# MLP input made from the new residual, its second half turned behind the MLP's first weight tile

**Trace summary.** One profiled execution on the slowest core, in us unless ns is written; L12 is line 12 of the kernel. 1 busy time (PEld: TensorE's weight loads), 2 busy tenths in 40 slices (PEclk: granted clock), 3 DMA queues, 4 the chain that ended last, 5 costly groups with the idle time before them and its releaser, 6 DMA issues. The chain is left out here.

```text
span 773.2 us, 10051 instructions; the slowest of 8 cores (770.1 to 773.2 us)
## 1 busy us (share of the span) xinstructions
PE 735.5 (95%) x3713; PEld 604.2 (78%) x3713; DVE 622.5 (81%) x807; ACT 419.0 (54%) x601; POOL 194.2 (25%) x271
## 2 busy tenths in 40 slices
PE   6999999999999999999999999998799999799997
PEld 6998878888887888878888666885677777578885
DVE  4657988779799787997878977787787878789886
ACT  5644265544425345253452565865576666477874
POOL 1000303308143181431814584300111120000000
PEclk9999999999999999999999999999999999999999
DMA  7825221322313212152132267649123318889990
GB/s 216 195 98 162 82 71 39 86 79 55 97 34 96 88 55 89 42 146 93 55 89 41 61 201 198 228 123 291 49 88 130 137 58 245 270 236 334 332 321 28
DMA packets 29584, 103.22 MB, mean 133 GB/s; under 512 B 4064, under 2 KB 4448, under 8 KB 29408
## 3 DMA queue, kind: packets, MB, share of 16 engines
q1 hardware_dynamic: 28368, 99.43, 41.1%
q0 software_dynamic: 1024, 3.15, 2.1%
q10 hardware_dynamic: 144, 0.00, 0.0%
HBM read 100.99 MB, written 1.57 MB: 133 GB/s over the span
## 5 line engine op out<-in xcount | busy, mean ns | idle before, releaser
L204 DVE TENSOR_TENSOR w_lo<-w_raw,w_hi 128x1024 fp32r<-128x1024 f32 (+1 forms) x116 | 147.3, 1302 | 57.4 <-ACT w_hi L199 56.9
L214 PE MATMUL proj<-hT,w_hi 128*128 128x512 f32 x384 | 156.8, 408 | 0.0
L215 PE MATMUL proj<-hT,w_hi 128*128 128x512 f32 x384 | 151.6, 395 | 0.0
L216 PE MATMUL proj<-hT,w_lo 128*128 128x512 f32 x384 | 151.1, 393 | 0.0
L199 ACT ACTIVATE w_hi<-w_raw 128x1024 fp32r<-128x1024 f32 (+1 forms) x116 | 117.6, 1046 | 59.0 <-PE proj L216 43.1
L786 DVE SCALAR_TENSOR_TENSOR conv_sum<-conv_in,vec,conv_sum 128x1024 f32<-128x1024 f32 x96 | 128.9, 1343 | 3.4
L214 PEld LDWEIGHTS proj<-hT,w_hi 128*128 128x128 f32 x384 | 72.2, 188 | 17.6 <-issue 1.7
L215 PEld LDWEIGHTS proj<-hT,w_hi 128*128 128x128 f32 x384 | 72.3, 188 | 17.2 <-issue 1.7
L216 PEld LDWEIGHTS proj<-hT,w_lo 128*128 128x128 f32 x384 | 72.2, 188 | 16.7
L574 POOL TENSOR_TENSOR conv_in<-conv_in,vec 128x14 f32<-128x14 f32 x48 | 12.1, 252 | 267.0 <-ACT conv_in L681 266.9
L735 ACT ACTIVATE conv_sum<-conv_sum 128x1024 f32<-128x1024 f32 x24 | 25.5, 1061 | 73.1 <-DVE conv_sum L786 72.9
(11 more groups left out here) (385 smaller groups left out, 1737.3 us busy)
## 6 DMA issues: line engine op xcount, KB each, us to landing
w_raw<-in_stream SPq DMA_DIRECT2D x120, 512.0 KB, 5.6
w_raw_ahead<-in_stream SPq DMA_DIRECT2D x49, 512.0 KB, 8.2
n_x<-in_x SPq DMA_DIRECT2D x8, 512.0 KB, 8.6
group_rows<-in_rows POOLq DMA_DIRECT2D x8, 256.0 KB, 4.4
w_raw<-in_stream SPq DMA_DIRECT2D x4, 352.0 KB, 9.7
scratch_y<-y_off POOLq DMA_DIRECT2D x8, 128.0 KB, 3.0
probs<-scratch_y SPq DMA_DIRECT2D x1, 1024.0 KB, 9.6
tail_post_row<-in_rows SPq DMA_DIRECT2D x2, 512.0 KB, 13.4
```

Source lines behind the costliest of these rows:

```text
L204: self.nc.vector.tensor_tensor(self.lo_of(n)[:, cs], self.raw_of(n)[:, cs], self.hi_of(n)[:, cs].bitcast(F32), ALU.subtract).then_inc(self ...
L214: pe.matmul(out, a[0], b[0], start=start, stop=False)
L215: pe.matmul(out, a[0], b[1], start=False, stop=False)
L216: return pe.matmul(out, a[1], b[0], start=False, stop=stop)
```

**Old kernel.**

| what | value |
|---|---|
| time, median of 3 executions | 774.24 us (772.93 to 774.5) |
| the profiled execution's own time | 774.97 us |
| its span, slowest core (all: 770.1 to 773.2) | 773.2 us |
| TensorE matmuls busy | 735.5 us (95%) |
| VectorE busy | 622.5 us (81%) |
| ScalarE busy | 419.0 us (54%) |
| TensorE busy from 660 to 673 us | 10.07 of 13 us |
| TensorE busy from 673 to 682 us | 6.54 of 9 us |
| TensorE busy from 700 to 720 us | 20.00 of 20 us |
| DMA share from 673 to 682 us, from 700 to 720 us | 0.20, 1.00 |

**Computes.**

```python
def rms_norm(x, w):
    y = x * lax.rsqrt(jnp.mean(x * x, axis=-1, keepdims=True) + EPS)
    return y * w
...
# y_ssm, y_mla: outputs of the two branches, (1, 1024, 1024)
mixed = (g_ssm * y_ssm + g_mla * y_mla) @ w_out           # 1024 x 1024
x = x + rms_norm(mixed, norm_mix_post)

hm = rms_norm(x, norm_mlp_pre)
ff = jnp.square(jax.nn.relu(hm @ w_up)) @ w_down          # 1024 x 4096, 4096 x 1024
x = x + rms_norm(ff, norm_mlp_post)
```

**Modification.** Before, the MLP's input is made without the residual: x times the MLP's row, and the MLP's row times the norm's row, are made ahead (`mixed_x`, and `pre_row` in place), w_out's result is multiplied by the latter product (`mixed_w`), and one operation joins them with the inverse root. The residual is made apart, later. After, each half of the residual is made first (w_out's result by `post_row`, by the inverse root, plus x), and the MLP's input is that half times `pre_row`. The two products of rows and the two of `mixed_w` are gone. TensorE turns the first half, multiplies the MLP's first tile, and turns the second half behind it. The order of the splits and squares on ScalarE and VectorE follows. The squares of the first two norms go to a buffer of their own instead of `mixed`. The spare matmuls that TensorE runs in the wait are 12 instead of 9.

```diff
-        mixed_x, mixed_w = ff[1], ff[0]
+        squares = ff[1]
...
             def square(n, h, source):
-                nc.scalar.activation(junk[:, half_columns(h)], source[:, half_columns(h)], ACT.Square, scale=ROOT_OF_WIDTH,
+                to = junk if n == 2 else squares
+                nc.scalar.activation(to[:, half_columns(h)], source[:, half_columns(h)], ACT.Square, scale=ROOT_OF_WIDTH,
                                      accum_out=stat[:, n, h:h + 1]).then_inc(squared, 1)
...
                     rooting(0)
-                    split(HM)
-                    for h in range(2):
-                        act.wait_ge(x1_done, h + 1)
-                        square(1, h, x)
+                    act.wait_ge(x1_done, 1)
+                    square(1, 0, x)
+                    split(HM, (0,))
+                    act.wait_ge(x1_done, 2)
+                    square(1, 1, x)
+                    split(HM, (1,))
                     rooting(1)
...
                 if n == after_tile(T_FF - 1):
-                    dve.wait_ge(mixed_x_done, 2)
-                    weigh(0, 0, pre_row, mixed_w, mixed_w_done)
+                    dve.wait_ge(row_in, 32)
+                    dve.wait_ge(x_in, 16)
                     weigh(0, 0, post_row)
                 w.split_lo(dve, n)
-                if n == T_OUT + KT - 2:
-                    dve.wait_ge(row_in, 32)
-                    dve.wait_ge(x_in, 16)
-                    nc.vector.tensor_tensor(mixed_x[:], x[:], pre_row[:], ALU.mult).then_inc(mixed_x_done, 1)
-                    dve.wait_ge(mixed_x_done, 1)
-                    nc.vector.tensor_tensor(pre_row[:], pre_row[:], post_row[:], ALU.mult).then_inc(mixed_x_done, 1)
...
                     for h in range(2):
                         cs = half_columns(h)
                         if h:
-                            weigh(0, 1, pre_row, mixed_w, mixed_w_done)
-                        dve.wait_ge(mixed_w_done, h + 1)
-                        nc.vector.scalar_tensor_tensor(out=mixed[:, cs], in0=mixed_w[:, cs], scalar=root[:, 0:1], in1=mixed_x[:, cs],
-                                                       op0=ALU.mult, op1=ALU.add).then_inc(hm_done, 1)
-                    split(HM)
-                    weigh(0, 1, post_row)
-                    dve.wait_ge(weighted_done, 2)
-                    for h in range(2):
-                        cs = half_columns(h)
+                            weigh(0, 1, post_row)
+                        dve.wait_ge(weighted_done, h + 1)
                         nc.vector.scalar_tensor_tensor(out=x[:, cs], in0=weighted[:, cs], scalar=root[:, 0:1], in1=x[:, cs],
                                                        op0=ALU.mult, op1=ALU.add).then_inc(x1_done, 1)
+                        dve.wait_ge(x1_done, h + 1)
+                        if h:
+                            split(HM, (0,))
+                        nc.vector.tensor_tensor(mixed[:, cs], x[:, cs], pre_row[:, cs], ALU.mult).then_inc(hm_done, 1)
+                    split(HM, (1,))
                     mean(1)
                     inverse(1)
...
                     if n == T_OUT:
                         turn(MIX, mixed, mixed_done, (1, 2), (1,))
+                    if n == T_FF:
+                        turn(HM, mixed, hm_done, (1, 2), (1,))
...
-            for _ in range(9):
+            for _ in range(12):
                 pe.matmul(acc[1][:, 0:HALF], attT[0][:, 0, :], attT[0][:, 0:HK, :], start=True, stop=True)
-            turn(HM, mixed, hm_done, (1, 2))
+            turn(HM, mixed, hm_done, (1, 2), (0,))
```

More of the change, by code:

```diff
@@ L1758, in stage_tail @@
         x1_done, hm_done = sem("x1_done"), sem("mlp_in_done")
-        half_done, mixed_x_done, mixed_w_done = sem("product_half_done"), sem("x_times_mlp_row"), sem("weighted_times_mlp_row")
+        half_done = sem("product_half_done")
         squared, mean_done, rooted, rstd_done = sem("tail_squared"), sem("tail_means"), sem("tail_roots"), sem("tail_rstds")
@@ L1888, in mix, with weigh @@
                 nc.vector.tensor_tensor(mixed[:, cs], mixed[:, cs], partial[:, cs], ALU.add).then_inc(mixed_done, 1)
-            def weigh(n, h, row, to=weighted, done=weighted_done):
+            def weigh(n, h, row):
                 cs = half_columns(h)
                 dve.wait_ge(squared, 2 * n + h + 1)
-                nc.vector.tensor_tensor(to[:, cs], acc[2][:, cs], row[:, cs], ALU.mult).then_inc(done, 1)
+                nc.vector.tensor_tensor(weighted[:, cs], acc[2][:, cs], row[:, cs], ALU.mult).then_inc(weighted_done, 1)
             for n in range(T_MLA + HL + 4, T_END):
                 if n == after_tile(T_FF - 1):
-                    dve.wait_ge(mixed_x_done, 2)
-                    weigh(0, 0, pre_row, mixed_w, mixed_w_done)
+                    dve.wait_ge(row_in, 32)
+                    dve.wait_ge(x_in, 16)
                     weigh(0, 0, post_row)
                 w.split_lo(dve, n)
-                if n == T_OUT + KT - 2:
-                    dve.wait_ge(row_in, 32)
-                    dve.wait_ge(x_in, 16)
-                    nc.vector.tensor_tensor(mixed_x[:], x[:], pre_row[:], ALU.mult).then_inc(mixed_x_done, 1)
-                    dve.wait_ge(mixed_x_done, 1)
-                    nc.vector.tensor_tensor(pre_row[:], pre_row[:], post_row[:], ALU.mult).then_inc(mixed_x_done, 1)
                 if n == T_OUT:
```

**Outcome.** Faster: a run takes 0.54% less time than it did.

The changed kernel is faster: its time is 0.9946 of the time before, with a 95% interval of 0.993 to 0.9963. On 774.24 us that is 770.1 us, 4.2 us less (2.9 to 5.4). The median of 16 executions is 771.23 us; beside them the kernel before had 778.93 us, a median raised by disturbed executions, which the ratio leaves out.

What follows compares the result with a forecast made beforehand. The prediction took TensorE's waiting for VectorE's queue, not multiplying, as the bound. Gains of 3.7 us to the inverse root, minus 0.25, plus 0.2 for the second low clock, make 3.65 us less: 770.6 us, range 768.8 to 772.6.

Steps and rivals of the forecast that it cites:

- main term: Up to the first norm's inverse root: dropping both row products shortens the wait and lifts the clock, together about 3.7 us.
- The wait at w_out's last tile: TensorE's wait for that tile's low part shrinks from 2.57 us to about 0.2 us; that half ends 2.4 us earlier.
- The low clock behind it: Behind w_out's last-tile wait: clock 0.87 over 13 us, some 1.7 us lost, expected to go with the wait.
- The prediction took off something: Ahead of the inverse root: the mean queues behind a weight tile's low part, eating part of the lead; no separate size.
- The MLP's first matmul 0.8 us later: Behind the inverse root: residual and its product with the row replace one 0.75 us operation, so this matmul comes 0.8 us later.
- The MLP's fourth tile 0.25 us later, relative to the root: Turning the second half later postpones the second norm's root; the tile's high part comes at 7.6 instead of 7.35 us.
- the net of the stretch behind the root: Behind the inverse root: 0.25 us lost at the fourth tile, 0.2 us gained as a chance of a better clock.
- the 0.2 us for the second low stretch: Behind the fourth tile's wait, shrinking to about 1.4 us: half a chance of part of a loss up to 1.1 us.
- The rival that the prediction named: Behind the first turn: a new 1.5 us TensorE gap brings a third, longer low-clock stretch, 776 us; chance of slower 0.03.

**Why the prediction was right in its main term and missed behind the norm.**

The main cause of the gain is the removal of two products of rows, 1.23 us each, from VectorE's queue ahead of the low part of w_out's last tile. TensorE waited 2.57 us for that low part, 2.4 us of it because of them, and this idle time brought on a stretch at low clock (1.2 instead of 2.4 GHz, 0.43 instead of 0.23 us per matmul) that cost 1.56 us more on seven of eight cores. The proof goes both ways. With those two products alone put back into the changed kernel, it took 1.0002 of the time before (0.9985 to 1.002): nothing was left of the 4.2 us. With them alone taken out of the kernel before, it took 0.9959 of it (0.9941 to 0.9977), 3.2 of the 4.2 us; the stage from w_out's first matmul to the kernel's last one, in the mean of the cores, became 3.6 of its 4.25 us shorter.

The whole sum, in the mean of the cores: 4.25 us are 2.3 us without any low clock (114.2 - 111.9), and 1.4 us for a first low stretch that is gone on seven of eight cores, 1.0 us for a second one, behind the norm, that is gone on five of eight, less 0.4 us for a third one that is new on three of eight. The first 2.3 us are measured against the kernel before with spare matmuls in both of its long waits.

- **The wait at w_out's last tile.** The prediction said that it would shrink from 2.57 us to 0.2 us: it measures 0.17 us. Right.
- **The low clock behind it.** Forecast: it goes with the wait, for the most part, and the inverse root of the first norm ("the root") comes 3.7 us sooner. Measured: 3.95 us on seven cores and 2.4 us on the one that had no low clock before, 3.76 us in the mean. That the idle time was the cause is shown by ten spare matmuls in the wait of the kernel before: the wait stayed, and the root came at 16.84 us on all eight cores instead of 18.4 us on seven. The prediction took off something because the mean would queue behind a tile's low part; it did so, but that low part ended just as the mean became ready (665.00 and 664.98 us), so it cost nothing. The queue does cost 0.53 us where both of the old products of w_out's left half are kept: with only the two row products taken out of the kernel before, the root came 14.98 us behind w_out's first matmul instead of 14.45 us.
- **The MLP's first matmul 0.8 us later.** The forecast was that the residual and its product with the row cost this much where one operation stood. It comes 3.96 us behind the root instead of 3.17 us, 0.79 us later. Right.
- **The MLP's fourth tile 0.25 us later, relative to the root.** The count was 7.6 us from the first operation with the inverse root to this tile's high part, where 7.35 us stood before; it measures 7.39 us. Without a low clock the tile starts at 10.02 us instead of 9.97 us, 0.05 us later: the sign was right, the size five times too large. Turning the second half behind the first tile does postpone the second norm's root: with both halves turned ahead of that tile, this root came 0.9 us sooner, and so did the fourth tile on the two cores without a low clock.
- **The step that missed: the net of the stretch behind the root.** The prediction made it -0.05 us (0.25 us lost, 0.2 us gained as a chance of a better clock). Measured in the mean of the cores is a gain of 0.49 us (88.37 - 87.40 = 0.97 us gained, 10.45 - 9.97 = 0.48 us lost). The mis-sized term is the 0.2 us for the second low stretch: it measures 0.97 us. The prediction read that stretch from one core's mean clock between 673 and 682 us, put it at 1.1 us at most, and gave the removal a small chance. In fact it cost 1.56 us on five of eight cores (on that core it ran on to 682.9 us, past the end of the window), and behind the shorter wait (1.23 instead of 2.46 us) it was on none. With both long waits of the kernel before filled by spare matmuls, it was on none either. Against this stands the third low stretch of the next point, which the sum had at nothing and which took 0.43 us.
- **The rival that the prediction named came true in part.** A third low stretch behind the new wait of 1.57 us did appear, on three of eight cores. It cost them 1.0 to 1.3 us and not enough to make the kernel slower. With six spare matmuls in that wait, none of eight cores had it, in the one execution measured.

The predicted 770.6 us stands beside 770.1 us from the ratio, a forecast gain of 3.65 us beside 4.2 us. The stretch behind the root, 0.5 us better than forecast in the mean, is nearly all of the difference. That the two sums lie so close is partly luck: behind the root a gain five times the forecast one met a loss twice the forecast one.

One part of the change was not tried apart: the spare matmuls in the wait for the root, 12 instead of 9. The products put back alone, with the 12 in place, undid the gain, so they are not its main cause; what they do for the clock behind the norm is not shown.

Two pages bear on the durations. The Trainium skill, page "VectorE: DVE Perf Modes", section "The TRN2 errata — SBUF-src ops pay a fixed extra latency per instruction", gives (N + 151) / 0.96 ns for tensor_tensor in fp32; for N = 1024 this makes an estimate of 1.224 us. The trace agrees, with 1.22 and 1.23 us for the two products of rows. The Trainium skill, page "TensorE: Matmul & The Clock Gate", section "Wait — 56ns, not 53.3ns?", gives 426.7 ns from start to start for 512 columns at 1.2 GHz and 215.7 ns at 2.4 GHz; the traces agree at the low clock with 0.43 us, and at the full one have 0.22 to 0.24 us, so there the measurement decides.

**What to carry to other kernels.**

When an in-order queue feeds the engine that sets the end, look at what stands ahead of its next delivery: work made early to shorten a later step costs its full time there if that queue has no slack, and here two such products cost 2.4 us to save 0.8 us at the MLP's first matmul, of which 0.05 us was left three tiles later. Count the clock with the wait: a wait of TensorE of 2.57 us cost 1.56 us more in slow matmuls on seven of eight cores, and spare matmuls in it gave this part back though the wait for the weights stayed. Read such a stage on all cores, since one core's mean clock shows neither how often a low stretch comes nor what it costs.

**What the runs showed of the hardware.**

- Short idle times of TensorE brought on a low clock, on some cores and not on others: a wait of 2.57 us on seven of eight cores (and again with the two products put back), one of 2.46 us on five of eight, on four with the first wait filled and on three with the two products taken out, one of 1.57 us on three of eight (on four with the products put back), one of 1.23 us on none. Most stretches cost 1.56 us where nothing behind them took it up, one 1.36 us, and four 1.4 us with both halves turned ahead (112.4 against 111.0 us).
- With the second half turned behind the first tile, a low clock on that tile also delayed the second norm's root, from 7.72 to 8.69 us behind the first one on one core, and with it the weight split behind it.
- The core that had no low clock behind the first wait (16.84 us to the root instead of 18.4 us) had it behind the second. With the first wait filled, the second still had it on four of eight cores; with both filled, it was on none. So filling one wait does not keep the low stretch from the other. The stage was then 1.6 us shorter in the mean, which the time, 0.9991 (0.9973 to 1.0009), does not resolve.
